# Gate and up products side by side, router on column groups, combination and output in halves

**Trace summary.** One profiled execution on the slowest core, in us unless ns is written; L12 is line 12 of the kernel. 1 busy time (PEld: TensorE's weight loads), 2 busy tenths in 40 slices (PEclk: granted clock), 3 DMA queues, 4 the chain that ended last, 5 costly groups with the idle time before them and its releaser, 6 DMA issues.

```text
span 1443.9 us, 21772 instructions
## 1 busy us (share of the span) xinstructions
PE 1401.4 (97%) x9082; PEld 865.0 (60%) x9082; DVE 407.7 (28%) x1173; ACT 240.9 (17%) x516; POOL 39.7 (3%) x70
## 2 busy tenths in 40 slices
PE   5999999999999999999999999999999999999997
PEld 3546779856555555555555577896655555555554
DVE  1585532511111111111147742233111111111112
ACT  2244520121000000000023343011110000000001
POOL 0000000000000000000000000000000000000000
PEclk9999999899999999999999999999999999999999
DMA  9966886199999999999997664736999999999994
GB/s 369 389 243 266 311 344 271 66 398 405 417 426 427 428 428 428 428 428 428 425 365 291 233 229 185 286 117 241 403 410 429 426 428 428 429 428 429 428 428 183
DMA packets 62592, 509.81 MB, mean 353 GB/s; under 512 B 7872, under 2 KB 10688, under 8 KB 31808
## 3 DMA queue, kind: packets, MB, share of 16 engines
q1 hardware_dynamic: 60496, 507.83, 85.6%
q10 hardware_dynamic: 2032, 1.10, 0.2%
HBM read 507.81 MB, written 1.05 MB: 352 GB/s over the span
## 4 chain that ended last, share of the span: by engine, by line
PE 87%; DMA 6%; DVE 4%; SPq 2%; ACT 1%; issue 1%; ACTq 0%; DVEq 0%
PE bank L1603 30%; PE bank L1624 14%; PE bank L1636 8%; PE bank L1401 7%; PE bank L1474 7%; DMA extra<-in_w_up_dram 5%; PE bank L1509 4%; PE bank L1490 4%; PE bank L1592 2%; PE bank L1612 1%; SPq L578 1%; PE bank L1439 1%; PE bank L1457 1%; PE bank L1378 1%; PE bank L1428 1%; DVE ring L968 1%
## 5 line engine op out<-in xcount | busy, mean ns | idle before, releaser
L1603 PE MATMUL bank<-ring,hT 128*64 128x256 f32 x3264 | 385.5, 390 | 2.5 <-DMA ring<-in_w_up_dram 2.5
L1603 PEld LDWEIGHTS bank<-ring,hT 128*64 128x64 f32 x3264 | 223.5, 134 | 143.6 <-issue 9.8
L1236 DVE SCALAR_TENSOR_TENSOR work<-work,bank 128x256 f32<-128x256 f32 x64 | 27.0, 422 | 483.3 <-ACT work L872 483.3
L1624 PE MATMUL bank<-ring,work 128*64 128x512 f32 x672 | 153.5, 598 | 0.0
L1401 PE MATMUL bank<-ring,hT 128*128 128x512 f32 (+1 forms) x320 | 127.7, 558 | 2.5 <-ACT hT L744 2.5
L1636 PE MATMUL bank<-work,hT 64*128 64x256 f32 x1024 | 127.8, 389 | 2.0 <-DVE hT L1244 2.0
L1474 PE MATMUL bank<-hT,ring 128*128 128x256 f32 x512 | 117.3, 383 | 0.0
L1244 DVE COPY hT<-bank 128x512 f32<-128x512 f32 x64 | 44.3, 692 | 257.9 <-PE bank L1624 257.9
L1636 PEld LDWEIGHTS bank<-work,hT 64*128 64x128 f32 x1024 | 93.6, 186 | 37.1 <-issue 24.3
L1474 PEld LDWEIGHTS bank<-hT,ring 128*128 128x128 f32 x512 | 95.8, 192 | 12.6 <-issue 0.7
L1401 PEld LDWEIGHTS bank<-ring,hT 128*128 128x128 f32 x320 | 60.9, 192 | 67.4 <-issue 63.2
(11 more groups left out here) (186 smaller groups left out, 1003.8 us busy)
## 6 DMA issues: line engine op xcount, KB each, us to landing
ring<-in_w_gate_dram SPq DMA_DIRECT2D x64, 2048.0 KB, 19.7
ring<-in_w_up_dram SPq DMA_DIRECT2D x42, 2048.0 KB, 20.5
ring<-in_w_down_dram SPq DMA_DIRECT2D x42, 2048.0 KB, 22.2
ring<-in_w_ada_dram SPq DMA_DIRECT2D x24, 2048.0 KB, 12.7
extra<-in_w_up_dram SPq DMA_DIRECT2D x22, 2048.0 KB, 21.7
extra<-in_w_down_dram SPq DMA_DIRECT2D x22, 2048.0 KB, 21.1
ring<-in_w_in_dram SPq DMA_DIRECT2D x16, 2048.0 KB, 12.8
ring<-in_w_out_dram SPq DMA_DIRECT2D x4, 2048.0 KB, 13.7
```

Of the source, the lines that this page charges most:

```text
L1603: ins = pe.matmul(dst[64 * half:64 * half + 64, g * 256:g * 256 + 256], xb[:, cc, :], wv[:, cc, :, half, :], start=(cc == 0 and g == 0), s ...
L1624: ins = pe.matmul(bank[DOWN][64 * out_half:64 * out_half + 64, :], hx[:, j, v * P + 64 * half:v * P + 64 * half + 64], wv[:, m, :, out_hal ...
```

**Old kernel.**

| what | value |
| --- | --- |
| median of 3 runs | 1445.74 us |
| the profiled execution, its own time | 1445.73 us |
| its span | 1443.9 us |
| granted TensorE clock, mean of the span | 0.989 |
| PE busy | 1401.4 us (97%) |
| DVE busy | 407.7 us (28%) |
| ACT busy | 240.9 us (17%) |
| HBM read | 507.81 MB |

**Task.**

```python
def grouped_moe(h, w_router, w_gate, w_up, w_down):
    ...
    probs = jax.nn.softmax((hf @ w_router).astype(jnp.float32), axis=-1)
    pg = probs.reshape(T, N_GROUPS, EXPERTS_PER_GROUP)
    group_score = lax.top_k(pg, TOP_K)[0].sum(-1)
    g_sel = jnp.argmax(group_score, axis=-1).astype(jnp.int32)
    in_group = pg[jnp.arange(T), g_sel]
    top_w, top_j = lax.top_k(in_group, TOP_K)
    ...
        return (jax.nn.silu(xblk @ w_gate[e]) * (xblk @ w_up[e])) @ w_down[e]
    ...
x = x + gt2 * grouped_moe(h, w_router, w_gate[l], w_up[l], w_down[l])
```

**Change tried.** Gate and up of an expert, each a matmul of 256 columns on either column half before, become one matmul of 512 columns each, gate on the low half of the array and up on the high half; one semaphore tells that both are done, and it frees both weight buffers. ScalarE and VectorE follow the new layout (gate on partitions 0 to 63, up on 64 to 127). The gathers of the first six experts move behind gate and up. The router's product runs on four column groups, with a second small matmul that adds the four parts; the softmax subtracts the maximum on VectorE; the counts of earlier experts come from a scan on VectorE and two matmuls with ones instead of from a turned copy; filler matmuls get a new shape. The last combination tells of its halves, and the residual sums, the next norm's squares and the output's transposes follow in that order (DONE).

```diff
+DONE = [0, 1, 4, 5, 2, 3, 6, 7]
...
-WARM = (30, 12, 42)
+WARM = (30, 12, 32)
...
-                return {"wg": s_gd, "wu": s_ud, "wd": s_yd}[k], NE * l + it[2] + 1
+                return {"wg": s_gu, "wu": s_gu, "wd": s_yd}[k], NE * l + it[2] + 1
...
+                act.activation(part_sum, ps(g)[:, 0:T], ACT.Copy).then_inc(s_part, 1)
...
-                    ins = act.activation(rt[:, 0, t * NE:(t + 1) * NE], rt[:, 0, t * NE:(t + 1) * NE], ACT.Exp,
-                                         bias=rt[:, 1, t:t + 1], scale=1.0, accum_out=rt[:, 2, t:t + 1])
-                ins.then_inc(s_rexp, 1)
+                act.activation(rt[:, 0, :], rt[:, 1, :], ACT.Exp).then_inc(s_rexp, 1)
...
+                def tanh_gate(e, j, s_done, s_tanh, s_free=None):
                     act.wait_ge(s_done, e + 1)
-                    act.activation(th[:, j], bank[GU + j][:, 0:256], ACT.Tanh, scale=0.5).then_inc(s_tanh, 1)
+                    if s_free is not None and not (isinstance(e, int) and e == 0):
+                        act.wait_ge(s_free, e)
+                    act.activation(th[0:64, :], bank[GU + j][0:64, :], ACT.Tanh, scale=0.5).then_inc(s_tanh, 1)
...
+                dve.tensor_tensor(rows(1), rows(0), rt[:, 3, 0:TT].unsqueeze(2).to_broadcast([P, TT, NE]),
+                                  ALU.subtract).then_inc(s_rmax, 1)
...
+                dve.wait_ge(s_sel, l + 1)
+                for t in range(TT):
+                    ins = dve.tensor_tensor_scan(cum[:, t, 1:NE + 1], ones[:, 0:NE], rt[:, 15, t * NE:(t + 1) * NE], 0.0,
+                                                 ALU.mult, ALU.add)
+                ins.then_inc(s_cum, 1)
+
+                link(dve.tensor_reduce(rt[:, 2, 0:TT], rows(0), AX.X, ALU.add))
                 link(dve.reciprocal(rt[:, 3, 0:TT], rt[:, 2, 0:TT]))
                 link(dve.tensor_tensor(grp(6), grp(6), rt[:, 3, 0:TT].unsqueeze(2).to_broadcast([P, TT, NG]), ALU.mult))
-                full_wait(dve, ("CNT", l))
-                dve.tensor_copy(ccol[:, :], ps(("CNT", l))[0:NE, 0:P]).then_inc(s_cnt, 1)
...
             def swish(e, j, s_tanh, s_swish, s_hid):
 
+                low, high = slice(0, 64), slice(64, 128)
                 dve.wait_ge(s_tanh, e + 1)
-                dve.scalar_tensor_tensor(th[:, j], th[:, j], 1.0, bank[GU + j][:, 0:256], ALU.add, ALU.mult).then_inc(s_swish, 1)
+                dve.scalar_tensor_tensor(th[high, :], th[low, :], 1.0, bank[GU + j][low, :], ALU.add, ALU.mult).then_inc(s_swish, 1)
                 dve.wait_ge(s_swish, e + 1)
-                dve.scalar_tensor_tensor(hs[:, j].rearrange("p (v n) -> p n v", v=2), th[:, j].rearrange("p (n v) -> p n v", v=2),
-                                         0.5, bank[GU + j][:, 256:512].rearrange("p (n v) -> p n v", v=2),
-                                         ALU.mult, ALU.mult).then_inc(s_hid, 1)
+                quads = lambda a: a.rearrange("p (q m) -> p m q", m=4)
+                for half, rows in ((0, low), (1, high)):
+                    m = slice(2 * half, 2 * half + 2)
+                    ins = dve.scalar_tensor_tensor(hs[rows, j].rearrange("p (v q) -> p v q", v=2), quads(th[high, :])[:, m, :], 0.5,
+                                                   quads(bank[GU + j][high, :])[:, m, :], ALU.mult, ALU.mult)
+                ins.then_inc(s_hid, 1)
...
-                dve.wait_ge(s_cb, NE * (l + 1))
-                for cc in range(DC):
+                for i, cc in enumerate(DONE):
+                    dve.wait_ge(s_last, 2 * l + 1 + i // 4)
                     dve.scalar_tensor_tensor(xT[:, cc, :], bank[ACC + cc // 2][:, (cc % 2) * T:(cc % 2 + 1) * T],
                                              mod[:, l, 5, cc:cc + 1], xT[:, cc, :], ALU.mult, ALU.add).then_inc(s_x2, 1)
...
-                for _ in range(n):
-                    pe.transpose(bank[NBANK - 1][:, 0:P], ident, ident)
+                for _ in range(n // 4):
+                    pe.matmul(bank[NBANK - 1][:, 0:T], ident, con[:, 0:T], start=True, stop=True)
...
-                        ins = pe.matmul(ps(g)[:, t * P:t * P + NE], xT[:, cc, t * P:(t + 1) * P], wr_scaled[:, cc, :],
-                                        start=(cc == 0 and t == 0), stop=(cc == DC - 1), skip_group_check=True)
+                for n in range(2):
+                    for u in range(4):
+                        ins = pe.matmul(ps(g)[32 * u:32 * u + 32, 0:T], wr_scaled[:, 4 * n + u, :], xT[:, 4 * n + u, :],
+                                        start=(n == 0), stop=(n == 1), skip_group_check=True)
+                full_inc(ins, g)
+                keep_clock(l, 8)
+                g = ("LOGIT", l)
+                begin(g)
+                pe.wait_ge(s_stack, 1)
+                pe.wait_ge(s_part, l + 1)
+                for t in range(TT):
+                    ins = pe.matmul(ps(g)[:, t * NE:(t + 1) * NE], part_sum[:, t * P:(t + 1) * P], stack[:, :],
+                                    start=(t == 0), stop=True, skip_group_check=True)
                 full_inc(ins, g)
                 sel = rt[:, 15, :]
                 keep_clock(l, WARM[2])
-                g = ("CNT", l)
+                g = ("POS", l)
                 begin(g)
                 pe.wait_ge(s_sel, l + 1)
-                for t in range(TT):
-                    ins = pe.matmul(ps(g)[0:NE, 0:P], sel[:, t * NE:(t + 1) * NE], ones, start=(t == 0), stop=(t == TT - 1))
-                full_inc(ins, g)
-
-                g = ("POS", l)
-                begin(g)
                 pe.matmul(ps(g)[:, 0:NE], upper, sel[:, 0:NE], start=True, stop=False, skip_group_check=True)
                 pe.matmul(ps(g)[:, NE:2 * NE], ones, sel[:, 0:NE], start=False, stop=False, skip_group_check=True)
                 pe.matmul(ps(g)[:, NE:2 * NE], upper, sel[:, NE:2 * NE], start=False, stop=False, skip_group_check=True)
-                pe.wait_ge(s_cnt, l + 1)
-                ins = pe.matmul(ps(g)[:, 0:2 * NE], ccol[:, :], upper[0:NE, 0:NE].unsqueeze(1).to_broadcast([NE, 2, NE]),
-                                start=False, stop=True, skip_group_check=True)
+                pe.wait_ge(s_cum, l + 1)
+                for t in range(TT):
+                    ins = pe.matmul(ps(g)[:, 0:2 * NE], ones, cum[:, t, 0:NE].unsqueeze(1).to_broadcast([P, 2, NE]),
+                                    start=False, stop=(t == TT - 1), skip_group_check=True)
                 full_inc(ins, g)
 
                 g = ("START", l)
                 begin(g)
                 for t in range(TT):
-                    pe.matmul(ps(g)[:, NE:2 * NE], ones, sel[:, t * NE:(t + 1) * NE], start=(t == 0), stop=(t == TT - 1))
-                ins = pe.matmul(ps(g)[:, 0:NE], ccol[:, :], upper[0:NE, 0:NE], start=True, stop=True)
+                    pe.matmul(ps(g)[:, NE:2 * NE], ones, sel[:, t * NE:(t + 1) * NE], start=(t == 0), stop=(t == TT - 1),
+                              skip_group_check=True)
+                for t in range(TT):
+                    ins = pe.matmul(ps(g)[:, 0:NE], ones, cum[:, t, 0:NE], start=False, stop=(t == TT - 1),
+                                    skip_group_check=True)
                 full_inc(ins, g)
 
                 g = ("RANK", l)
...
-            def gate_up(g, wt, dst, xb, s, parts=(), value=0):
-
-                wv = wt.rearrange("p (c n u v) -> p c n u v", c=DC, u=2, v=2)
+            def gate_up(gate_w, up_w, dst, xb, s, parts=(), value=0):
+
+                wv = [w.rearrange("p (c n) -> p c n", c=DC) for w in (gate_w, up_w)]
                 for cc in range(DC):
                     if parts and cc % 4 == 0:
                         pe.wait_ge(parts[cc // 4], value)
-                    for half in range(2):
-                        ins = pe.matmul(dst[64 * half:64 * half + 64, g * 256:g * 256 + 256], xb[:, cc, :],
-                                        wv[:, cc, :, half, :],
-                                        start=(cc == 0 and g == 0), stop=(cc == DC - 1), skip_group_check=True)
-                if s is not None:
-                    ins.then_inc(s, 1)
+                    for u in range(2):
+                        ins = pe.matmul(dst[64 * u:64 * u + 64, :], xb[:, cc, :], wv[u][:, cc, :],
+                                        start=(cc == 0), stop=(cc == DC - 1), skip_group_check=True)
+                ins.then_inc(s, 1)
...
+                    if last and k % 2:
+                        ins.then_inc(s, 1)
+                if not last:
+                    ins.then_inc(s, 1)
...
-                        gate_up(0, weights("wg", e, more), bank[GU + j], xb, s_gd, XC if e == 0 else (), l + 1)
-                        if e < 6:
-                            if e == 0:
-                                pe.wait_ge(s_Sl, l + 1)
-                            if e == 1:
-                                pe.wait_ge(s_xsp, 6 * l + 1)
-                            if e >= 2:
-                                pe.wait_ge(s_yc, n - 1)
```

(105 more changed lines are left out.)

13 lines of the change are left out of this document (3 added, 10 removed).

**Effect.** Change in run time: +0.41%.

The changed kernel took 1450.77 us (median of 12 runs, 1448.22 to 1454.37) where the kernel before took 1444.87 us (12 runs, 1442.06 to 1448.79) on the same chips: ratio 1.0041, 95% interval 1.0033 to 1.0050. It is 5.9 us slower. The two profiled executions span 1443.9 and 1448.6 us, and their difference of 4.7 us can be followed through the trace; the other 1.2 us of the difference between the medians cannot.

A forecast was written before the change was run, and what follows sets the result against it. TensorE and DMA both full in the expert loop, DMA setting its end; layer 0: 0 + 3.3 - 1.0, layer 1: 0 + 3.3 - 2.7, together about 2.5 us later, 1448.2 us; predicted 1448.0 us, range 1442.0 to 1452.5.

The forecast's parts named there:

- within 0.2%: Whole kernel: the changed time stays within 0.2% of the time before; chance 0.40.
- slower: Whole kernel: the change makes it slower; chance 0.38.
- 3.3 - 1.0 for layer 0: Layer 0: 3.3 us added at the last expert, about 1 us given back by residuals starting after half the last combination.
- 3.3 - 2.7 for layer 1: Layer 1: 3.3 us added at the last expert, 2.7 us given back by residuals and the output's transposes in halves.
- The main cause: Last expert: gate cannot run while up weights are in flight; 7.16 us follow instead of 3.85, 3.3 us per layer.
- The router's gain of 2.8 us a layer: Router: the wait for logits, the exponent and the turned counts leave the path, 2.8 us earlier per layer.
- the logits' wait: Router: the 1.16 us wait for logits goes, in each layer.
- the exponent: Router: the exponent loses an estimated 0.4 us per layer.
- the turned counts: Router: the turned counts lose an estimated 1.2 us per layer.
- a way in which the kernel could get faster: First gather: denser TensorE work keeps the clock up, 1.5 us more per layer; with full router gain, 1440 us.
- The later release: Early expert loop: one semaphore frees both buffers, first reload 3.3 us later, costing an estimated 2.9 us per layer.
- the predicted "0": Each layer before the last expert's products: the later release eats the router's gain, net 0 us.

The follow-up runs named there:

- the late release: The kernel before, with an expert's gate weight buffer released only when its up product is done too: 1453.51 us against 1445.63 us, ratio 1.0061.
- the wait at expert 31: The kernel before, with TensorE waiting for up weights before the gate product at experts 13, 19, 25 and 31: 1454.89 us against 1445.57 us, ratio 1.0058.

**Why the prediction was right, and where it missed.**

The prediction was 1448.0 us, some 2 us slower than the kernel before, with a range of 1442.0 to 1452.5 us. Measured were 1450.77 us against 1444.87 us, 5.9 us or 0.41% slower. The direction and the range held, and so did the mechanism of the loss. Its size did not: it is more than twice the predicted one, and "within 0.2%" had been given a higher chance (0.40) than "slower" (0.38). The terms that were written down, 3.3 - 1.0 for layer 0 and 3.3 - 2.7 for layer 1, add up to 2.9 us and not to the 2.5 us of the sum. The two profiled executions lie 4.7 us apart. Layer 0 came out as added up (0.1 + 2.4 us for 0 + 2.3). The other 1.7 us sit in layer 1: 1.1 us ahead of its last up weights, where nothing was expected, and 0.6 us at the output, which gave back less.

**The main cause, as predicted.** At the end of each layer's expert loop TensorE waits for the last up weights, and the DMA engines, 100% busy at 428 GB/s before and after, decide when they arrive: about 430.5 us after the first gate product in both kernels. Before, the last expert's gate product ran in that wait, and only 3.85 us of up product followed it. With both products interleaved over the two halves of the array, all 7.09 us follow. That is 3.24 us a layer; the prediction had said 3.3. The new product alone on the old kernel (with its single semaphore and the gathers behind it) made it 6.3 us slower (ratio 1.0049, 1.0032 to 1.0066), with 3.2 us more between the last up weights and the next projection; everything else of the change without it was 1.6 us faster than the kernel before (0.9988, 0.9978 to 0.9997). Making the last gate product of the old kernel wait for the up weights, with nothing else changed, cost 9.3 us (1.0058, 1.0041 to 1.0075); in its trace 3.6 us a layer are the gate product behind the load, and the rest is a lower clock after the longer wait.

**The faster product is worth next to nothing in the loop.** It was expected to take 7.16 instead of 7.40 us, most of the gain turning into waiting; it took 7.02. TensorE's waits for up weights grew from 4.4 to 34.1 us over both layers, and the last one of layer 0 ended at 714.07 us, where it had ended at 714.00.

**The router's gain of 2.8 us a layer: wrong, and the step that failed.** The sum had the logits' wait (1.16 us), the exponent (0.4) and the turned counts (1.2) off the path in both layers, and no price for the clock. Two things were wrong with it.

The clock is the first. The filler, matmuls on constants that keep TensorE busy while the router selects, became eight matmuls, and TensorE then sat idle for 3.88 us until the small matmuls that need the selection. The granted clock fell to 0.50, and 5.3 us instead of 3.7 passed until the gather behind them. In layer 0 the small matmuls began 1.5 us earlier, but the first gate product started 0.3 us later than before, not 2.8 us earlier. With twice the filler the idle time was 0.41 us, the clock there 0.94, the first gate product 2.5 us earlier than in the changed kernel, and the kernel took 1446.75 us (1.0011 instead of 1.0041 of the kernel before). The prediction did name the clock, but only as a way in which the kernel could get faster. The Trainium skill, "TensorE: Matmul & The Clock Gate", section "HAM oscillation — how this bites in real kernels", describes a kernel in which each wait for weights made the next products start at the halved clock; the trace agrees for this idle stretch, with 0.91 in it and 0.50 behind it.

The size is the second. Even with twice the filler the router was 2.1 us faster than before in layer 0 and 0.9 us in layer 1. The 1.16 us were read in layer 0, where the logits' matmuls ran at a clock of 0.79; in layer 1 they ran at 1.00 and the wait was 0.22 us. And without the turned counts the small matmuls reached the gather 0.3 us sooner (3.4 instead of 3.7 us, with twice the filler), not 1.2 us.

**The later release, 2.9 us a layer: the mechanism was right, its size here wrong.** In the old kernel, a gate buffer released only after the up product delayed the last up weights by 4.5 and 3.7 us and cost 7.9 us in all (1.0061, 1.0040 to 1.0081). In the changed kernel the first reload was 3.6 us later and the last up weights were not. Two things work against the cost: by the chain one of the first experts takes 15.10 us where it took 15.62, 0.52 us less and not 0.24, and the up buffer is now released ahead of the gather instead of behind it. That these two undo the cost is argued from the traces and was not run by itself. The router gain (2.8 us) and this cost (2.9 us), both wrong, were about the same size, so the predicted "0" until the last up weights of layer 0 was met by luck.

**Given back.** Residual sums after half of the last combination: predicted 1 us, found 0.9 us (28.67 against 27.80 us with the product as before). The output in halves: predicted 1.7 us; from the first residual sum to the end of the span it was 10.9 us before and 9.7 after, 1.2 us.

**Not foreseen.** In layer 1's attention, which the change does not touch, 16 matmul instructions took 5.31 instead of 3.62 us at a granted clock of 0.68, with 1.5 us lost in the layer. The last section says what can be said of it.

In sum, of the 4.7 us between the profiled executions 2 x 3.24 us are the last product, about -0.9 us a layer and -1.2 us once were given back, -0.8 us came in the loops, and 2.0 us were lost ahead of the first gate products: 1.5 us in layer 1's attention at the lower clock, the rest in the routers, where the clock took back what the change had gained.

**What to carry to other kernels.**

Where a stream of weights decides when a loop ends, look at what can still run while its last load is in flight: work that needs only the earlier loads belongs there, and two products that start together give it away, however much faster they are in the steady state. Release each buffer as early as before when products are merged: in the old kernel a gate buffer freed 5.8 us later in the first expert, and later in every other, brought the last weights 4.5 and 3.7 us later. When a step off TensorE's path gets faster or the filler is reshaped, look again at what fills TensorE until the next dependent matmul: a few microseconds of idle time can cost the whole gain in clock. And read a wait in every layer before it is counted in every layer.

**What the runs showed of the hardware.**

- A wait of 4.73 us halved the clock for part of what followed. With the last gate product held back behind the up load, the granted clock was 0.50 for the first 4.6 us of gate and up, which took 10.00 us (layer 0, mean clock 0.73) and 9.64 us (layer 1) instead of 7.4. With 1.4 us of idle time at the same place the changed kernel's product took its 7.09 us.
- Two column halves with 512 columns each took 7.02 us for 16 matmuls; with 256 columns each, 32 matmuls took 7.40 us. Fewer and longer matmuls over the same weights were 5% faster.
- In layer 1's attention the clock fell in some profiled executions and not in others, with the same code there. From the first projection to attention's last residual sums 219.7 us passed in the kernel before and in the one with the product alone; it was 221.1 to 221.2 us in the changed kernel, with more filler, with the late release and with the wait at expert 31, and 222.9 in the kernel with everything but the product. Both kinds come after the same idle time, 2.39 or 2.40 us, ahead of one stretch of matmuls. What decides it stayed open. The Trainium skill, "TensorE: Matmul & The Clock Gate", Part 1, section "What's actually happening", says that the activity is watched in a free-running window, so that the same kernel can see different numbers of slow matmuls; no run here shows such a window.
